# Latent attention in rounded parts: up-projections with features on partitions in a two-layer decoder trunk

**Trace summary.** The page is one execution under the profiler, slowest core; times in us unless marked ns, Lnnn a source line. Parts: engine busy times, 40 slices in busy tenths (PEclk is TensorE's granted clock), DMA queues, the critical chain, the costliest instruction groups (busy, mean ns, idle before and its releaser), DMA issues. The chain is left out here.

```text
span 689.9 us, 10538 instructions
## 1 busy us (share of the span) xinstructions
PE 665.3 (96%) x3852; PEld 538.4 (78%) x3852; DVE 394.1 (57%) x982; ACT 338.7 (49%) x804; POOL 241.9 (35%) x209
## 2 busy tenths in 40 slices
PE   6999999999999999999999999999999999999996
PEld 4988877788887665679998897878788777556995
DVE  4413599868669375540470257985968755555114
ACT  5523634666333647952353355456543553787120
POOL 1442541434242942002424534325422467020030
PEclk9999999999999999999999999999999999999999
DMA  8448877323222213012362697552322220120202
GB/s 252 138 169 223 240 216 254 124 78 109 76 77 77 78 61 123 1 43 82 124 183 76 214 273 207 146 152 77 110 77 76 77 78 23 58 104 1 92 31 92
DMA packets 68763, 80.97 MB, mean 117 GB/s; under 512 B 12853, under 2 KB 54453, under 8 KB 68713
## 3 DMA queue, kind: packets, MB, share of 16 engines
q1 hardware_dynamic: 68713, 80.31, 38.1%
HBM read 69.77 MB, written 13.94 MB: 121 GB/s over the span
## 5 line engine op out<-in xcount | busy, mean ns | idle before, releaser
L684 POOL TENSOR_TENSOR w_low<-w_raw,w_high 128x512 fp32r<-128x512 f32 (+2 forms) x156 | 199.8, 1313 | 364.2 <-ACT w_high L726 364.1
L1236 PE MATMUL bank<-uT,w_high 128*128 128x512 f32 x400 | 159.7, 399 | 0.0
L1238 PE MATMUL bank<-uT,w_low 128*128 128x512 f32 x400 | 157.8, 394 | 0.0
L1237 PE MATMUL bank<-uT,w_high 128*128 128x512 f32 x400 | 157.4, 393 | 0.0
L834 ACT ACTIVATE probs<-probs,negmax 128x128 f32<-128x128 f32 (+3 forms) x160 | 88.8, 557 | 51.6 <-DVE negmax L1085 50.4
L726 ACT ACTIVATE w_high<-w_raw 128x1024 fp32r<-128x1024 f32 (+2 forms) x78 | 76.4, 1031 | 28.5 <-DMA w_raw<-in_w_out 24.4
L1236 PEld LDWEIGHTS bank<-uT,w_high 128*128 128x128 f32 x400 | 75.2, 188 | 17.4 <-issue 1.4
L1238 PEld LDWEIGHTS bank<-uT,w_low 128*128 128x128 f32 x400 | 75.0, 188 | 17.7
L1237 PEld LDWEIGHTS bank<-uT,w_high 128*128 128x128 f32 x400 | 75.2, 188 | 16.2
L1236 PE MATMUL bank<-w_high,mix 128*128 128x256 f32 x256 | 72.1, 282 | 0.2 <-DVE gate L1095 0.2
L1237 PE MATMUL bank<-w_low,mix 128*128 128x256 f32 x256 | 71.6, 280 | 0.0
(11 more groups left out here) (153 smaller groups left out, 1048.1 us busy)
## 6 DMA issues: line engine op xcount, KB each, us to landing
w_raw<-in_w_in SPq DMA_DIRECT2D x27, 1024.0 KB, 5.5
w_raw<-in_w_out SPq DMA_DIRECT2D x8, 1024.0 KB, 4.9
parts_dram<-staging SPq DMA_DIRECT2D x12, 512.0 KB, 5.6
strips<-strips_dram SPq DMA_DIRECT2D x24, 256.0 KB, 5.6
dqk<-parts_dram SPq DMA_DIRECT2D x24, 256.0 KB, 4.4
hX<-in_x SPq DMA_DIRECT2D x8, 512.0 KB, 5.4
qidx<-parts_dram SPq DMA_DIRECT2D x12, 256.0 KB, 4.3
w_raw<-in_w_in SPq DMA_DIRECT2D x4, 512.0 KB, 5.6
```

The costliest lines, as they stand in the source:

```text
L684: ins = nc.gpsimd.tensor_tensor(w_low[:, s, ks, 0:w], w_raw[:, s, ks, 0:w], w_high[:, s, ks, 0:w].bitcast(F32), ALU.subtract)
L1236: nc.tensor.matmul(out_ap, lh, rh, start=start, stop=False)
L1237: nc.tensor.matmul(out_ap, lh, rl, start=False, stop=False)
L1238: return nc.tensor.matmul(out_ap, ll, rh, start=False, stop=stop)
```

**Timings so far.**

| what | value |
| --- | --- |
| median time of 3 runs | 691.1 us (691.07 to 691.25) |
| span of the profiled execution | 689.9 us |
| PE (matrix) busy | 665.3 us, 96% |
| PEld (weight load, overlaps PE) | 538.4 us, 78% |
| DVE (vector) busy | 394.1 us, 57% |
| ACT (scalar) busy | 338.7 us, 49% |
| POOL busy | 241.9 us, 35% |
| granted matrix clock in each fortieth of the span | 9 tenths or more |

**Computes.**

```python
def mla_branch(c_q, c_kv, k_rope, q_norm, kv_norm, w_uq, w_ukv, cos, sin):
    q = (rms_norm(c_q, q_norm) @ w_uq).reshape(bsz, seq, A_HEADS, A_NOPE + A_ROPE)      # 192 -> 4 x (64 + 32)
    q_nope = q[..., :A_NOPE]
    q_rope = apply_rope(q[..., A_NOPE:], cos[:, None, :], sin[:, None, :])
    kv = (rms_norm(c_kv, kv_norm) @ w_ukv).reshape(bsz, seq, A_HEADS, A_NOPE + A_V)     # 128 -> 4 x (64 + 64)
    k_nope, v = kv[..., :A_NOPE], kv[..., A_NOPE:]
    k_rope = apply_rope(k_rope, cos, sin)                                              # one 32-wide key for all heads
    s = (q_nope . k_nope + q_rope . k_rope) * (A_NOPE + A_ROPE) ** -0.5, causal
    o = softmax(s) @ v
```

**Change tried.** The low-rank latents and the up-projection weights, scaled by the norm weights, are split into a rounded part and a rest on the scalar and vector engines. Queries (aq, one unit a head) and keys (ak, one a pair of heads) come out with features on partitions, values (av) by token. The norm's row factors are spread over 128 partitions by two further wide/spread steps (10 and 11). A query's 128 features are 64 plain, 32 rotary times cosine, and 32 rotary with the halves exchanged (a rearranged load of the weight) times sine; the key's rotary part is made to match by one product with a 0/1 matrix (akr). A's scores contract over 128 rows in place of 96. The weight loads become 11 transfers a layer in place of 3. The step aup no longer exists, so the cost count that places weight conversions no longer counts it.

```diff
-    scores 9 0 1, turn 8 0, turn 8 1, norm 8, aup_head, unit ga 1, mix 6, turn 8 2, scores 9 1 4, aup 0, turn 8 3, aup 1, turn 9 0, norm 9
-    scores 10 0 1, turn 9 1, aturn 0, wide 6, scores 10 1 4, aup 2
-    scores 11 0 1, turn 9 2, scores 11 1 4, norm 10, spread 6, turn 9 3, aturn 1, pv 6, aup 3, turn 10 0, aturn 2, turn 10 1, turn 10 2, mix 7, norm 11, turn 10 3, aturn 3, turn 11 0, turn 11 1, wide 7
+    scores 9 0 1, turn 8 0, turn 8 1, norm 8, wide 10, unit ga 1, mix 6, akr, turn 8 2, scores 9 1 4, wide 11, spread 10, turn 8 3, aq 0, turn 9 0, norm 9
+    scores 10 0 1, spread 11, turn 9 1, aq 1, wide 6, scores 10 1 4, ak 0
+    scores 11 0 1, turn 9 2, scores 11 1 4, norm 10, spread 6, turn 9 3, aq 2, pv 6, av 0, turn 10 0, ak 1, turn 10 1, turn 10 2, mix 7, norm 11, turn 10 3, aq 3, turn 11 0, turn 11 1, wide 7, av 1
...
-            cost += {"unit": 1 if s[0] == "unit" and GROUPS[GI[s[1]]][2] else 2, "aup": 1, "pv": 1}.get(s[0], 0)
+            cost += {"unit": 1 if s[0] == "unit" and GROUPS[GI[s[1]]][2] else 2, "pv": 1}.get(s[0], 0)
...
 scalar engine
+                if kind == "aweights":
+                    for chunk in range(2):
+                        nc.scalar.activation(wuq_high[:, chunk], wuq[:, chunk], ACT.Copy,
+                                             scale=gq[:, l, chunk:chunk + 1]).then_inc(wa_high, 1)
+                    nc.scalar.activation(wukv_high[:], wukv[:], ACT.Copy, scale=gkv[:, l:l + 1]).then_inc(wa_high, 1)
+                if kind == "asplit":
+                    nc.scalar.activation(latq_high[:], latq[:, 0, :], ACT.Copy).then_inc(lat_high, 1)
+                    nc.scalar.activation(lat_both[0:HD, :], latq[0:HD, 1, :], ACT.Copy).then_inc(lat_high, 1)
+                    nc.scalar.activation(latkv_high[:], latkv[:], ACT.Copy).then_inc(lat_high, 1)
...
 vector engine
+                if kind == "aq":
+                    nc.vector.tensor_tensor(aqk[:, 0, step[1], :], bank[:, unit_bank(n), :], rowq[:], ALU.mult
+                                            ).then_inc(emptied_by["dve"], 1)
...
 matrix engine
+                if kind == "akr":
+                    nc.tensor.matmul(b[HD:P, :], turn_kr[HD:P, :], latq[HD:P, 1, :], start=True, stop=True
+                                     ).then_inc(unit_ready, 1)
+                if kind == "aq":
+                    three(b, wuq_high[:, 0, h, :], wuq_low[:, 0, h, :], latq_high[:], latq_low[:], True, False)
+                    nc.tensor.matmul(b, wuq_high[:, 1, h, :], lat_both[:], start=False, stop=False)
+                    nc.tensor.matmul(b, wuq_low[0:HD, 1, h, :], lat_both[0:HD, :], start=False, stop=True
+                                     ).then_inc(unit_ready, 1)
+                if kind == "ak":
+                    three(b, wukv_high[:, 0, cs], wukv_low[:, 0, cs], latkv_high[:], latkv_low[:], True, True
+                          ).then_inc(unit_ready, 1)
+                if kind == "av":
+                    for half in range(2):
+                        ins = three(b[:, 256 * half:256 * (half + 1)], latkv_high[:, ts], latkv_low[:, ts],
+                                    wukv_high[:, 1, :], wukv_low[:, 1, :], True, True)
+                    ins.then_inc(unit_ready, 1)
-                if kind == "aup":
-                    nc.tensor.matmul(b, latq[:, 0, ts], wuq[:, 0, :], start=True, stop=False)
-                    nc.tensor.matmul(b, latq[0:64, 1, ts], wuq[0:64, 1, :], start=False, stop=True
-                                     ).then_inc(unit_ready, 1)
-                    nc.tensor.matmul(b, latkv[:, ts], wukv[:], start=True, stop=True).then_inc(unit_ready, 1)
-                if kind == "aturn":
-                    for i, tok in enumerate((tokq, tokk)):
-                        for h in range(HEADS):
-                            ins = nc.tensor.transpose(b[0:A_QK, h * P:(h + 1) * P], tok[tb % 2][:, h, :], ident[:])
-                        ins.then_inc(unit_ready, 1)
```

More of the change, by code:

```diff
@@ L34 @@
 BUCKETS = 32
+A_LOADS = 11
 TABLE_W = SEQ + P
@@ L74 @@
 SEL_BLOCKS = (3, 2, 1)
-N_CONSTS = 12
+N_CONSTS = 13
 TOPK_ROUNDS = 3 * TOPK // 8
@@ L85 @@
 NPV = len(PV_JOBS)
-NWIDE = NPV - HEADS
+A_Q, A_KV = NPV, NPV + 1
 WID = [P * (q + 1) for q in range(NB)]
@@ L147 @@
 STEPS = layer_steps()
+WIDE_ORDER = [s[1] for s in STEPS if s[0] == "wide"]
+NWIDE = len(WIDE_ORDER)
 def sequence():
@@ L174, in units_of @@
         return ["act"] if step[1:] == ("cq", 0) else ["dve"]
-    if k in ("dnorm", "spread"):
+    if k in ("asums", "akr", "av") or step == ("spread", A_KV):
+        return ["act"]
+    if k in ("dnorm", "spread", "aq", "ak"):
         return ["dve"]
[L177 to L184, removed]
     return []
@@ L216, in highs @@
     return full * UNIT_HIGH.count(True) + UNIT_HIGH[:rest].count(True)
-ROOTS = [(l, s) for l, s in SEQUENCE if s[0] in ("hmean", "dsquares", "aup_head", "y")]
+ROOTS = [(l, s) for l, s in SEQUENCE if s[0] in ("hmean", "dsquares", "aroot", "y")]
 ROOT_AT = {r: i for i, r in enumerate(ROOTS)}
@@ L330, in trunk @@
         room("wukv", 2 * KB)
-        room("wuq", 3 * KB)
+        room("wuq", 4 * KB)
+        room("rope", 2 * KB)
         room("wide", 4 * KB)
         room("sq", 6 * KB + 256)
-        room("small", 4 * KB)
+        room("small", 3 * KB + 512)
         w_raw = at("w_raw", "raw", [P, SLOTS, KC, GW], F32)
@@ L367, in trunk @@
         latq = at("latq", "latent", [P, 2, SEQ], F32)
-        wuq = at("wuq", "wuq", [P, 2, HEADS * A_QK], F32)
-        wukv = at("wukv", "wukv", [P, HEADS * P], F32)
         latkv = at("latkv", "latent", [P, SEQ], F32, skip=4 * KB)
+        latq_low = at("latq_low", "latent", [P, SEQ], F32R)
+        latkv_low = at("latkv_low", "latent", [P, SEQ], F32R, skip=4 * KB)
+        latq_high = at("latq_high", "sq", [P, SEQ], F32R)
+        lat_both = at("lat_both", "sq", [P, SEQ], F32R, skip=2 * KB)
+        latkv_high = at("latkv_high", "sq", [P, SEQ], F32R, skip=4 * KB)
+        wuq = at("wuq", "wuq", [P, 2, HEADS, P], F32)
+        wuq_low = at("wuq_low", "wuq", [P, 2, HEADS, P], F32R)
+        wuq_high = at("wuq_high", "staging", [P, 2, HEADS, P], F32R, skip=4 * KB)
+        wukv = at("wukv", "wukv", [P, 2, HEADS * HD], F32)
+        wukv_low = at("wukv_low", "wukv", [P, 2, HEADS * HD], F32R)
+        wukv_high = at("wukv_high", "kidx", [P, 2, HEADS * HD], F32R)
+        rope = at("rope", "rope", [P, SEQ], F32)
+        rowq = at("rowq", "select", [P, SEQ], F32)
+        rowkv = at("rowkv", "select", [P, SEQ], F32, skip=2 * KB)
         u = [at(f"u{i}", f"probs{i}", [P, DM], F32) for i in range(2)]
@@ L392, in trunk @@
         ident = tiny("ident", [P, P])
-        cc = tiny("cc", [P, NB, A_ROPE])
-        ss = tiny("ss", [P, NB, A_ROPE])
+        turn_kr = tiny("turn_kr", [P, HD])
         wi = tiny("wi", [P, NB, IDXH])
@@ L553, in _ @@
             sp.dma_start(gq[:, :, 0], mla_q_norm[:, 0:P].rearrange("l p -> p l")).then_inc(consts_loaded, 16)
-            sp.dma_start(gq[0:QL - P, :, 1], mla_q_norm[:, P:QL].rearrange("l p -> p l")).then_inc(consts_loaded, 16)
+            for half in range(2):
+                sp.dma_start(gq[HD * half:HD * (half + 1), :, 1], mla_q_norm[:, P:QL].rearrange("l p -> p l")
+                             ).then_inc(consts_loaded, 16)
             sp.dma_start(gkv[:], mla_kv_norm.rearrange("l p -> p l")).then_inc(consts_loaded, 16)
@@ L622, in _ @@
                 if step == ("norm", 3):
-                    sp.dma_start(wuq[:, 0, :], mla_w_uq[l, 0:P, :]).then_inc(a_loaded, 16)
-                    sp.dma_start(wuq[0:QL - P, 1, :], mla_w_uq[l, P:QL, :]).then_inc(a_loaded, 16)
-                    sp.dma_start(wukv[:], mla_w_ukv[l]).then_inc(a_loaded, 16)
+                    hr = A_ROPE // 2
+                    for chunk, to, first, n in ((0, 0, 0, P), (1, 0, P, HD), (1, HD, P, HD)):
+                        rows = mla_w_uq[l, first:first + n, :].rearrange("p (h d) -> p h d", h=HEADS)
+                        dst = wuq[to:to + n, chunk, :, :]
+                        sp.dma_start(dst[:, :, 0:A_QK], rows).then_inc(a_loaded, 16)
+                        sp.dma_start(dst[:, :, A_QK:A_QK + hr], rows[:, :, A_QK - hr:A_QK]).then_inc(a_loaded, 16)
+                        sp.dma_start(dst[:, :, A_QK + hr:P], rows[:, :, HD:HD + hr]).then_inc(a_loaded, 16)
+                    pairs = mla_w_ukv[l].rearrange("p (h t d) -> p t h d", h=HEADS, t=2)
+                    for t in range(2):
+                        sp.dma_start(wukv[:, t, :].rearrange("p (h d) -> p h d", h=HEADS), pairs[:, t, :, :]
+                                     ).then_inc(a_loaded, 16)
                 if step == ("asums",):
@@ L800, in _ @@
                     elif step[1:] == ("cq", 1):
-                        nc.scalar.activation(latq[0:96, 1, :], b[0:96, :], ACT.Copy)
+                        nc.scalar.activation(latq[0:HD, 1, :], b[0:HD, :], ACT.Copy)
                         nc.scalar.activation(kidx[64:96, :], b[96:128, :], ACT.Copy)
@@ L851, in _ @@
```

(197 more changed lines are left out.)

39 lines of the change are left out of this document (14 added, 25 removed).

**After the run.** The kernel now needs 0.69% less time.

| | before | after |
| --- | --- | --- |
| median time | 691.09 us (689.23 to 691.25) | 686.03 us (683.77 to 686.44) |
| ratio | | 0.9931, 95% interval 0.9909 to 0.9952 |
| span of the profiled execution | 689.9 us | 681.8 us |

The change saves about 5.1 us.

A forecast was written before the change was run, and what follows sets the result against it. The matrix engine was taken as the bound: 1.3 us less matrix work, up to 1.5 us fewer waits and small gains, against about half a microsecond of new waits. Sum: 691.1 - 2.5 = 688.6 us, between 685.8 and 691.6.

The forecast's parts named there:

- The bound: Whole kernel: the matrix engine bounds it nearly everywhere, busy 665.3 of 689.9 us, granted clock 9 tenths or more in every slice.
- The two dangers: Vector engine's splits, row factors and read-outs delaying C's score shifting, or small weight transfers holding back another load: 693.5 us.
- Branch A's scores kept their price: Branch A's scores on the matrix engine: same columns, so price taken as unchanged although they contract over 128 rows.
- the price of a rounded product: Branch A's new query, key and value products: 0.394 us each for 512 columns, 0.280 us for 256.
- added work: Matrix engine, both layers: query, key and value products, spread-factor transposes and two float32 rotary-key products, 31.8 us.
- removed work: Matrix engine, both layers: float32 products and transposes of queries and keys, 33.1 us, plus 1.5 us of idle time.
- the splits of latents and weights lie earlier: Scalar engine: the splits lie outside the stretch where transposes of probabilities wait for it; no cost of their own given.
- all new waits: Waits for spread factors ahead of the first queries or for the vector engine's larger read-outs: about half a microsecond.
- a few tenths: Scalar engine loses twelve read-outs and eight aturn copies a layer where transposes of probabilities wait: perhaps a few tenths gained.
- The way to end slower: Vector engine delays or small weight transfers: two extra 1.5 us waits a layer, 693.5 us; slower by over 0.2%, chance 0.15.

**Why the prediction was right in direction and short by half in size.**

- **The main cause.** Branch A's stretch on the matrix engine, which sets the pace, became 5.2 us shorter in each layer (36.02 to 30.8 us between the last value product of branch B and branch A's first score), 10.4 us in all. About half, 5.3 us, is given back by a wait of 2.19 us a layer ahead of the stretch (0.37 us before) and by the lower clock that follows it in the second layer. What is left is the 5.1 us that were measured, 691.09 to 686.03 us. Forecast were 688.6 us, 2.5 us of gain, in a range of 685.8 to 691.6.

- **The bound was right.** The forecast took the matrix engine as what the time hangs on. It is 96% busy before and after, and what it was spared came off the end. The two dangers that the forecast named did not come: neither the 11 small weight transfers a layer (packets rise from 68763 to 75884) nor the vector engine's 7 us of additional work makes a wait of the matrix engine that was not there; its waits for the shifting of scores by the vector engine are 1.4 us before and 1.3 after. Branch A's scores kept their price, as the forecast assumed: from the second layer's first one to the end are 77.11 us before and 76.99 after.

- **The failed step: the price of a rounded product.** The prediction took busy time over number, 0.394 us for 512 columns and 0.280 us for 256, and arrived at 31.8 us of added work against 33.1 us removed, a net of 1.3 us. That quotient is how long one product is in flight. In a stream of them the next starts 0.23 us later (253.11 to 253.34 us in the trace after), and with the longer steps at the ends of a unit a query product cost 6.01 / 20 = 0.30 us, a value product of 256 columns 1.61 / 12 = 0.13 us. The added work was 2 x 11.3 = 22.6 us, not 31.8. The removed work, by starts, was 2 x 15.7 = 31.4 us with its waits, where the forecast had 33.1 + 1.5 = 34.6; its products were nearer to their price because a plain float32 product of 512 columns holds the engine for 0.96 us by starts and was priced at 1.1. With only the products put back to plain float32, and the new layout kept, the kernel took 691.79 us and branch A's stretch 33.7 us a layer: the rounded parts are worth 5.8 us, and the layout without its wait 2 x 2.3 = 4.7 us (36.02 - 33.69 and 36.02 - 33.66), together the 10.4.

- **How the profile could have told it.** The busy times of all matmul rows, shapes kept apart, added up to 1154.3 us in a span of 689.9. The Trainium skill, Perfetto Trace Analysis, section Identifying the Most-Contended Engine, says that matmul busy time is not a good measure of how close a kernel comes to the engine's limit, because matmuls are pipelined; this trace agrees that pipelining misleads, by that sum, though the Trainium skill has pipelined instructions look smaller and here the rows are too large. The Trainium skill, TensorE: Matmul & The Clock Gate, section Back-to-back issue gap, gives N / 2.4 + 2.5 ns between isolated products, 216 ns for 512 columns, and 131 ns as a sustained figure; the 0.23 us of this trace for rounded float32 parts is near the first and far from the second.

- **The other failed step: "the splits of latents and weights lie earlier".** With this the forecast put their cost on the scalar engine at nothing. They do lie earlier in the list, but not where the scalar engine had time. The rounding of the weights, 1.84 us, stood between a gate's read-out and the read-out of the last transposes that the next value product needs. The scalar engine takes its steps in the written order, so that product waited 1.82 us longer in each layer. The forecast had half a microsecond for all new waits; waits and clock together cost 5.3 us. With that one step moved ahead of the gate's read-out, into 3.6 us in which the scalar engine was waiting anyway, the kernel took 679.56 us, the wait was 0.37 us again and the clock stayed up.

- **What was not it.** The change also moves a weight conversion to a later place, which frees 2 us of the scalar engine in each layer. With the conversion put back the kernel took 686.32 us, and branch A's stretch behind it was as long as with the change (8.49 and 8.46 us to branch A's first score). The times of that run spread from 683.89 to 689.22 us, so an effect of one or two microseconds elsewhere is not excluded.

- **The errors had opposite signs,** and that is luck. The added work was put 9.2 us too high; the removed work was put 3.2 us too high, and the new waits with the clock 4.8 us too low; some 1.6 us saved between the neighbours were put at a few tenths. So the forecast looks better than its terms, and the measured time lies just inside its range.

- **The way to end slower.** The forecast named two extra waits of 1.5 us a layer, made by the vector engine, and 693.5 us. That time does not come out of these waits: added to 688.6 us they give 691.6, or 694.6 with two in each layer. A wait of about that size did come, made by the scalar engine; the gain was large enough to bear it.

**What to carry to other kernels.**

Price an instruction of a pipelined engine from the start of one to the start of the next in a stretch that looks like the new one; busy time over number is only good for instructions that do not overlap, and if the groups of a view add up to more than the span they do. Work that is taken off the bounding engine and prepared on another one has to be placed: look in that engine's timeline for the idle time that the preparation can fill, and keep it out from between a producer and the read-out that the bounding engine waits for next.

**What the runs showed of the hardware that was not expected.**

A wait of 2.19 us on the matrix engine can cost more than itself. After it the granted clock averaged 0.62 over the next 4.5 us, and a value product with the three small products behind it took 4.42 us in place of 2.78. With the same wait in both layers the clock fell in the second layer alone in two profiles, and in both layers in a third; what decides it is not settled here. With a wait of 0.37 us at that place the clock stayed up in both layers, in two profiles.

The Trainium skill, TensorE: Matmul & The Clock Gate, section What's actually happening, names two levels, 1.2 and 2.4 GHz, the lower after idle time. The rows agree on the levels, 0.50 of full speed from 571.5 to 573 us and 1.00 in the same place of the first layer; why one wait lowered the clock and another of the same length did not, they do not show.

The first products of the program run at about half their later rate, and for how long differs between executions. Products of 264 columns at the start of the kernel before, matrix engine's timeline:

```profile
18.66 0.42 PE L1236 MATMUL bank<-w_high,uT 128*128 128x264 f32 x1
18.88 0.42 PE L1237 MATMUL bank<-w_low,uT 128*128 128x264 f32 x1
```

and of the kernel after, the same view:

```profile
13.34 0.42 PE L1285 MATMUL bank<-w_low,uT 128*128 128x264 f32 x1
13.56 0.42 PE L1286 MATMUL bank<-w_high,uT 128*128 128x264 f32 x1
```

They start 0.22 us apart until 19.1 us in the one and until about 15 us in the other, 0.12 us apart afterwards. The clock shown for those stretches is 1.00 throughout, so the record does not show this change of rate. It made 2.25 us of difference between two kernels that run the same products there. It goes with the execution and not with the change: with the weights' rounding moved, the kernel has the changed program and the late change of rate, some 2.2 us behind that of the profile after. That is why medians were compared here and not profiled spans.
